# Turning the compression's cache pages in 32x32 blocks on VectorE instead of on TensorE

**Profiler page.** How to read it: one execution, slowest core, us unless ns; L and a number is a source line. 1 busy time by engine, 2 the same in 40 slices (tenths; PEclk the granted TensorE clock), 3 DMA queues, 4 the chain that set the end, 5 groups by cost and what they waited for, 6 DMA issues and landing times.

```text
span 1339.4 us, 26276 instructions
## 1 busy us (share of the span) xinstructions
PE 1268.5 (95%) x10116; PEld 1015.5 (76%) x10116; DVE 765.4 (57%) x1644; ACT 331.0 (25%) x819; POOL 250.5 (19%) x327
## 2 busy tenths in 40 slices
PE   7998898988999999999999999998889899999998
PEld 4454576756888888799999975565545579999998
DVE  1903745585667672377777428656434318768744
ACT  2123634432343321110000001347633311000000
POOL 1103000054332420112111011034023121112100
PEclk9998999999999999999999999999899999999999
DMA  8337798885645754335444532552056654444451
GB/s 285 139 107 269 248 324 291 279 284 204 227 166 173 260 202 154 126 126 173 142 138 139 195 126 70 189 157 87 18 172 222 220 188 158 158 141 155 130 174 36
DMA packets 151070, 236.11 MB, mean 176 GB/s; under 512 B 10626, under 2 KB 113282, under 8 KB 150530
## 3 DMA queue, kind: packets, MB, share of 16 engines
q1 hardware_dynamic: 138914, 203.09, 45.8%
q0 software_dynamic: 7872, 29.26, 6.4%
q10 hardware_dynamic: 4160, 2.10, 0.5%
HBM read 229.09 MB, written 13.64 MB: 181 GB/s over the span
## 4 chain that ended last, share of the span: by engine, by line
PE 84%; DVE 7%; ACT 3%; issue 2%; DMA 2%; SPq 1%; POOL 0%; POOLq 0%; ACTq 0%; DVEq 0%
PE ps L826 20%; PE ps L605 12%; PE ps L854 11%; PE ps L565 11%; PE ps L921 9%; PE ps L792 5%; PE ps L804 2%; PE ps L716 2%; PE ps L1087 2%; PE ps L611 2%; ACT big L1232 2%; PE ps L768 2%; PE ps L1128 1%; DMA ring<-in_cache_kv 1%; DMA ring<-in_w_in 1%
## 5 line engine op out<-in xcount | busy, mean ns | idle before, releaser
L605 PE MATMUL ps<-ring,xT 128*128 128x512 f32 (+1 forms) x384 | 158.6, 568 | 0.7 <-DMA ring<-in_w_in 0.7
L565 PE MATMUL ps<-ct,ring 128*128 128x128 f32 x960 | 139.9, 282 | 19.7 <-DMA ring<-in_cache_kv 4.7
L565 PEld LDWEIGHTS ps<-ct,ring 128*128 128x128 f32 x960 | 107.2, 142 | 60.4 <-issue 35.3
L921 PE MATMUL ps<-big,proj 128*128 128x168 f32 (+1 forms) x896 | 140.2, 310 | 1.7 <-DVE big L1944 1.7
L921 PEld LDWEIGHTS ps<-big,proj 128*128 128x128 f32 x896 | 131.3, 192 | 4.8 <-issue 4.3
L605 PEld LDWEIGHTS ps<-ring,xT 128*128 128x128 f32 x384 | 69.3, 190 | 78.1 <-issue 76.7
L826 PE MATMUL ps<-kT,proj 128*128 128x144 f32 x960 | 124.1, 286 | 0.0
L826 PEld LDWEIGHTS ps<-kT,proj 128*128 128x128 f32 x960 | 120.3, 190 | 0.0
L1232 ACT ACTIVATE big<-ps 128x512 f32<-128x512 f32 (+2 forms) x158 | 84.4, 552 | 104.7 <-PE ps L565 103.7
L2248 POOL TENSOR_TENSOR big<-rows 128x576 f32<-128x576 f32 x22 | 51.0, 2316 | 261.5 <-DVE rows L1840 228.1
L826 PE MATMUL ps<-xT,ring 128*128 128x144 f32 x640 | 84.9, 286 | 0.0
(11 more groups left out here) (312 smaller groups left out, 2112.6 us busy)
## 6 DMA issues: line engine op xcount, KB each, us to landing
ring<-in_cache_kv SPq DMA_DIRECT2D x128, 512.0 KB, 5.8
ring<-in_w_gu SPq DMA_DIRECT2D x44, 1024.0 KB, 7.7
ring<-in_w_in SPq DMA_DIRECT2D x11, 2048.0 KB, 7.9
ring<-in_w_down SPq DMA_DIRECT2D x16, 1408.0 KB, 6.3
ring<-in_cache_kv SPq DMA_DIRECT2D x128, 128.0 KB, 3.3
ring<-in_cache_kv POOLq DMA_DIRECT2D x128, 128.0 KB, 3.3
ring<-in_w_out SPq DMA_DIRECT2D x4, 2048.0 KB, 10.2
ring<-in_state_win SPq DMA_DIRECT2D x16, 512.0 KB, 5.3
```

The lines of the kernel that those rows point to most:

```text
L565: return nc.tensor.transpose(out, in_, C("ident", 0, rows, rows))
L605: last = mm(ps[b + t][:, 0:w], xT[:, k, t * P:(t + 1) * P], src[:, k, :], start=k == 0, stop=k == KD - 1)
L921: last = mm(cmp_out(u, si, n), w, XS[(4 * kp + si) % XB][:, o, 0:n], start=o == 0, stop=o == 7)
```

**Starting point.**

- measured time, median of 3: 1341.48 us (1340.06 to 1346.12)
- span of the profiled execution: 1339.4 us
- TensorE matmul busy in it: 1268.5 us (95%)
- VectorE busy: 765.4 us (57%)
- ScalarE busy: 331.0 us (25%)
- GpSimd busy: 250.5 us (19%)
- compression's products, first to last start: 294.5 to 525.8 us

**Task.**

```python
def compress_blocks(x, pe, w1, w2):            # x: (B, Tk, 4 heads, 64)
    B, Tk, H, D = x.shape
    r = CMP_BLOCK // CMP_STRIDE                # 32 // 16
    c = x.reshape(B, Tk // CMP_STRIDE, CMP_STRIDE, H, D)
    n_cmp = Tk // CMP_STRIDE - r + 1
    blocks = jnp.concatenate([c[:, j:j + n_cmp] for j in range(r)], axis=2)
    blocks = blocks + pe[None, None, :, None, :]
    flat = jnp.moveaxis(blocks, 3, 2).reshape(B, n_cmp, H, CMP_BLOCK * D)   # rows of 2048
    return jax.nn.silu(flat @ w1) @ w2         # w1: 2048 x 256, w2: 256 x 64
# k_cmp = compress_blocks(kv[:, :, 0], ...), v_cmp = compress_blocks(kv[:, :, 1], ...)
# cmp_start = arange(n_cmp) * 16; kv of past positions comes through the page table
```

**Patch.** VectorE transposes 32x32 blocks straight from the ring slot into KR, two pages (512 columns) in one instruction and eight instructions a pass; TensorE's 256 transposing matmuls and the 256 copies out of PSUM (128 on ScalarE, 128 on VectorE) are gone. A block transpose keeps each group of 32 partitions where it is, so the page transfers now place position `16*y + x` of a page on partition `8*x + y`: each group of 32 partitions then holds four positions of all eight chunks. The order of the 2048 rows of w1 (and of the position embedding) is permuted on the host to match what then stands in KR; the sums, the products and their shapes stay. The ring slot is now freed by VectorE's eighth turn, and the sums wait for the new semaphore `c_t`.

```diff
+        w1_q = cmp_w1q[0].rearrange("k (i p) n -> p k i n", p=P)     # used for the cached part's weights
...
-                entry, when = (("cmp", step[1]), k_p[1], 8 * (step[1] + 1)), at[("turned", step[1], 7)]
+                entry, when = (("cmp", step[1]), c_t, 8 * (step[1] + 1)), at[("turned", step[1], 7)]
...
+        def by_position(src):
+            return src.rearrange("g (y x) n -> x (g y) n", x=16)
...  SyncE's page loads; GpSimd's are changed in the same way
-                        src = c[page(sp, b, pg), :, part, :].rearrange("g s n -> (g s) n")
+                        src = c[page(sp, b, pg), :, part, :]
+                        if kind == "cmp":
+                            src = by_position(src)
...  TensorE
-            def turn_cmp(kp, g):
-                b2, i2, half = g // 4, g // 2 % 2, g % 2
-                if g == 0:
-                    cmp_src[0] = take(pe, "cmp", kp)
-                ...
-                if 8 * kp + g >= 2:
-                    pe.wait_ge(k_a[1], 8 * kp + g - 1)
-                    pe.wait_ge(k_d[1], 8 * kp + g - 1)
-                for r in range(4):
-                    a = (b2 * NPG + half * 4 + r) * KVW + i2 * P
-                    last = turn(ps[6 - 2 * half][:, r * P:(r + 1) * P], cmp_src[0][:, a:a + P])
-                last.then_inc(k_p[1], 1)
...  ScalarE
-            def keep_cmp(kp, g):
-                ...
-                x = ps[6 - 2 * half][0:64, :].rearrange("p (n o r) -> p n o r", o=8, r=2)
-                for par in range(2):
-                    last = copy(KR[b2][par * 64:par * 64 + 64, 2 * i2, :, 32 * half:32 * half + 32],
-                                x[:, :, :, par].rearrange("p n o -> p o n"))
-                last.then_inc(k_a[1], 1)
...  VectorE
-            def keep_cmp(kp, g):     # as ScalarE's, for partitions 64 to 127 of PSUM
+            def turn_pages(kp, g):
+                b2, r = g // 4, 2 * (g % 4)
+                if g == 0:
+                    cmp_src[0] = take(dve, "cmp", kp)
+                if kp >= 1 and g % 4 == 0:
+                    dve.wait_ge((c_x, c_g)[b2], 4 * kp)
+                a = (b2 * NPG + r) * KVW
+                v.transpose(KR[b2][:, :, :, 8 * r:8 * r + 16].rearrange("p h o (r y) -> p r (h o) y", r=2),
+                            cmp_src[0][:, a:a + 2 * KVW].rearrange("p (r n) -> p r n", r=2)).then_inc(c_t, 1)
...  sum_chunks (VectorE); sum_second (GpSimd) waits for c_t 8 * kp + 8 in the same way
-                dve.wait_ge(k_a[1], 8 * kp + 4)
-                dve.wait_ge(k_d[1], 8 * kp + 4)
+                dve.wait_ge(c_t, 8 * kp + 4)
...  on the host
+    pe = np.asarray(inputs["cmp_pe"])[0].reshape(2, 2, 4, 4, 2, 32).transpose(0, 1, 4, 3, 2, 5).reshape(2, 16, P)
+    w1 = np.asarray(inputs["cmp_w1"]).reshape(1, 2, 2, 4, 4, 2, 32, CH).transpose(0, 1, 2, 5, 4, 3, 6, 7)
+    arrays["cmp_w1q"] = np.ascontiguousarray(w1.reshape(1, 2, 2048, CH))
```

More of the change, by code:

```diff
@@ L105, in trunk @@
 def trunk(nc, off, x_prompt, x_sample, cache_kv0, cache_kv1, state_win, page_table, w_in0, w_out0, w_in1, w_out1,
-          cmp_w1, cmp_w2, w_gu, w_down, consts, gcol, grow, pecol,
+          cmp_w1, cmp_w2, w_gu, w_down, consts, gcol, grow, pecol, cmp_w1q,
           y_prompt, y_sample, kv0_prompt, kv0_sample, kv1_prompt, kv1_sample, win_prompt, win_sample, gate_scratch):
@@ L240, in trunk @@
         c_g = sem("cmp_second_data_summed")
+        c_t = sem("cmp_pages_turned")
         p_h, p_he, p_w, p_we = (sem(n) for n in ("pcmp_hidden", "pcmp_silu", "pcmp_out", "pcmp_kept"))
@@ L492, in _ @@
                         sp.dma_start(proj[:, t, 0:8 * CH].rearrange("p (i n) -> p i n", n=CH),
-                                     w1_h[:, 0, 8 * t:8 * t + 8, :]).then_inc(s_w1, 16)
+                                     w1_q[:, 0, 8 * t:8 * t + 8, :]).then_inc(s_w1, 16)
                     continue
@@ L542, in _ @@
                         c, b, pg, part = src
-                        src = c[page(sp, b, pg), :, part, :].rearrange("g s n -> (g s) n")
+                        src = c[page(sp, b, pg), :, part, :]
+                        if kind == "cmp":
+                            src = by_position(src)
+                        else:
+                            src = src.rearrange("g s n -> (g s) n")
                     sp.dma_start(dst, src).then_inc(s_slot[s], 16)
@@ L879, in second @@
                 last.then_inc(c_w, 1)
-            cmp_src = [None]
-            def turn_cmp(kp, g):
-                b2, i2, half = g // 4, g // 2 % 2, g % 2
-                if g == 0:
-                    cmp_src[0] = take(pe, "cmp", kp)
-                if 8 * kp + g == 1:
-                    pe.wait_ge(r_ps[0], 6)
-                    pe.wait_ge(r_sg, 6)
-                if 8 * kp + g >= 2:
-                    pe.wait_ge(k_a[1], 8 * kp + g - 1)
-                    pe.wait_ge(k_d[1], 8 * kp + g - 1)
-                for r in range(4):
-                    a = (b2 * NPG + half * 4 + r) * KVW + i2 * P
-                    last = turn(ps[6 - 2 * half][:, r * P:(r + 1) * P], cmp_src[0][:, a:a + P])
-                last.then_inc(k_p[1], 1)
             def product(i, part):
@@ L1163, in _ @@
                         fill(ps[6], 7)
-                    turn_cmp(*step[1:])
                 elif step[0] == "second":
@@ L1171, in _ @@
             pe.wait_ge(c_we, NB - 1)
-            pe.wait_ge(k_a[1], 64)
             project_out(0)
@@ L1427, in load_value_block @@
                 act.dma_start(R[:, 1 - t, 0:8 * P].rearrange("p (i n) -> p i n", n=P),
-                              w1_h[:, 1, 8 * t:8 * t + 8, 0:P]).then_inc(s_w1, 16)
+                              w1_q[:, 1, 8 * t:8 * t + 8, 0:P]).then_inc(s_w1, 16)
             def load_second_half():
@@ L1434, in load_second_half @@
                     act.dma_start(proj[:, t, 0:8 * CH].rearrange("p (i n) -> p i n", n=CH)[:, :, 0:P],
-                                  w1_h[:, 1, 8 * t:8 * t + 8, P:2 * P]).then_inc(s_w2, 16)
+                                  w1_q[:, 1, 8 * t:8 * t + 8, P:2 * P]).then_inc(s_w2, 16)
             def silu_cmp(u):
@@ L1536, in _ @@
                     keep_o(0, step[1])
-                elif step[0] == "turned":
-                    keep_cmp(*step[1:])
                 elif step[0] == "product" and step[2] == 1:
@@ L1597, in _ @@
             chained = [0]
+            cmp_src = [None]
             def link(ins):
@@ L1917, in ffn @@
                     add_down(cg)
-            def keep_cmp(kp, g):
-                b2, i2, half = g // 4, g // 2 % 2, g % 2
-                dve.wait_ge(k_p[1], 8 * kp + g + 1)
+            def turn_pages(kp, g):
+                b2, r = g // 4, 2 * (g % 4)
+                if g == 0:
+                    cmp_src[0] = take(dve, "cmp", kp)
                 if kp >= 1 and g % 4 == 0:
                     dve.wait_ge((c_x, c_g)[b2], 4 * kp)
[L1924 to L1928, removed]
+                a = (b2 * NPG + r) * KVW
+                v.transpose(KR[b2][:, :, :, 8 * r:8 * r + 16].rearrange("p h o (r y) -> p r (h o) y", r=2),
+                            cmp_src[0][:, a:a + 2 * KVW].rearrange("p (r n) -> p r n", r=2)).then_inc(c_t, 1)
             def sum_chunks(kp, si):
                 s, p, k = PRODUCTS[si], kp % 4, kp // 4
-                dve.wait_ge(k_a[1], 8 * kp + 4)
-                dve.wait_ge(k_d[1], 8 * kp + 4)
+                dve.wait_ge(c_t, 8 * kp + 4)
                 before = 4 * kp + si - XB
@@ L2162, in _ @@
                 elif step[0] == "turned":
-                    keep_cmp(*step[1:])
+                    turn_pages(*step[1:])
                 elif step[0] == "sums":
@@ L2227, in sum_second @@
             def sum_second(kp):
-                pool.wait_ge(k_a[1], 8 * kp + 8)
-                pool.wait_ge(k_d[1], 8 * kp + 8)
+                pool.wait_ge(c_t, 8 * kp + 8)
                 for si in range(4):
@@ L2276, in _ @@
                 for dst, (c, b, pg, part) in page_jobs_cmp(ring[:, place[name], :], name[1], 1):
-                    pool.dma_start(dst, c[page(pool, b, pg), :, part, :].rearrange("g s n -> (g s) n")).then_inc(s_half[place[name]], 16)
+                    pool.dma_start(dst, by_position(c[page(pool, b, pg), :, part, :])).then_inc(s_half[place[name]], 16)
                 if name[1] >= 1:
@@ L2348 @@
     arrays["grow"] = np.ascontiguousarray(np.broadcast_to(np.concatenate([np.asarray(a) for a in r])[None, :], (P, 6 * HD)))
-    pe = np.asarray(inputs["cmp_pe"])[0].reshape(2, 16, P)
+    pe = np.asarray(inputs["cmp_pe"])[0].reshape(2, 2, 4, 4, 2, 32).transpose(0, 1, 4, 3, 2, 5).reshape(2, 16, P)
     arrays["pecol"] = np.ascontiguousarray(pe.transpose(2, 0, 1).reshape(P, 32))
+    w1 = np.asarray(inputs["cmp_w1"]).reshape(1, 2, 2, 4, 4, 2, 32, CH).transpose(0, 1, 2, 5, 4, 3, 6, 7)
+    arrays["cmp_w1q"] = np.ascontiguousarray(w1.reshape(1, 2, 2048, CH))
     args = [nc.dram_tensor("in_" + n, a.shape, mybir.dt.from_np(a.dtype), kind="ExternalInput").ap() for n, a in arrays.items()]
```

**Predicted.** The prediction took TensorE to bound the compression's products: 1341.5 us, less 24.6 for turns between products, less 1 ahead of them, plus 2 of new waits, gave about 1317 us, between 1304 and 1331 us.

**Outcome.** The kernel now needs 0.79% less time.

The change makes the kernel faster, by a third to two fifths of what was forecast: 1333.2 us (median of 5 runs, 1328.82 to 1335.27) against 1341.48 us before. The medians lie 8.3 us apart. The ratio taken over all runs of both kernels is 0.9921, with a 95% interval of 0.9897 to 0.9944, which is 10.6 us less. 24.5 us were forecast.

A forecast was written before the change was run, and what follows sets the result against it.

The forecast's parts named there:

- TensorE sets the time: In the 231 us of the compression's products, TensorE is busy 58.95 and 59.24 us of two 60 us stretches.
- a turn costs it 0.44 us: Four transposing matmuls cost TensorE 0.44 us; 56 of 64 such turns lie between products, 24.6 us, all on the path.
- VectorE can carry the turns: Per pass VectorE needs 7.2 us for turns, 7 for sums, about 4 for the rest, within TensorE's 23 us.
- the side on which the kernel would have ended near 1352 us: VectorE transposes of 2 us or more make a pass 27 us; chance 0.06 for slower by over 0.5%.
- move the same rows of 1 KB: Page transfers keep the same 1 KB rows; the sum held no cost for them, only a stage a tenth shorter.
- The DMA share: In the compression's products, the share would go from 0.67 to about 0.75, still below full.
- some 2 us: New waits before products, since VectorE and GpSimd would sit at about four fifths of the tempo.
- the clock stays full: TensorE's products and turns were priced at the full clock; the sum had no term for a lower one.
- One microsecond from the head: The first eight turns, ahead of the products, where page loads and VectorE's sums end the waits, were counted as 1 us saved.
- The sum itself: Over the whole kernel, 1341.5 - 24.6 - 1 + 2, given as about 1317 us.

**Why the prediction was right in its direction and wrong in its size.**

**The main cause.** The change was forecast at 1317 us, 24.5 us less, and gained 8.3 us by the medians, 10.6 us by the ratio. Of the 14 to 16 us that are missing, some 6 to 10 us, the largest part that the runs single out, are the price of the new row order in the page transfers, which the forecast had put at nothing. With that order alone in the old kernel, TensorE still turning, the time rose by the factor 1.0074 [1.0047, 1.0102], 9.9 us. With the plain order in the changed kernel it was 1325.7 us instead of 1333.2 us, and the ratio to the old one 0.9876 [0.9842, 0.991] instead of 0.9921 [0.9897, 0.9944]; these two intervals overlap a little, from 0.9897 to 0.991. Loaded with page reads alone (one execution), the DMA engines needed 17% more packet time for the same bytes (22.7 against 19.4 us on average for 6.29 MB), and each issue on SyncE took 0.545 us instead of 0.333 us. With plain rows the kernel still stays 8.7 us above 1317 us; what the runs show of that rest is told below.

**That TensorE sets the time and that a turn costs it 0.44 us: right.** The forecast took 56 turns out of the products for 24.6 us. With plain rows, turned by VectorE, the products took 209.0 us instead of 231.4 us, 22.4 us less. That is near what the forecast's price gives: 24.6 us, less 5.9 us of new waits for transfers, and 3.0 us more for the waits for copies of turned pages, which left with the turns.

**That VectorE can carry the turns: right.** I estimated 0.7 to 1.1 us for a transpose of 512 columns; it took 0.68 us, just below that and about as much as a copy of 512 columns out of PSUM in the same kernel (0.69 us). Whether the 32-byte runs on the output cost anything was not tested apart. The page "Vector Engine (DVE) Microarchitecture Reference" of the Trainium skill, "The reshape front-end and per-opcode configuration", says that the transposing mode sustains one element per cycle and lane; the trace agrees in so far as the transpose is no slower than that copy. No turn by VectorE held back a product, and the side on which the kernel would have ended near 1352 us, a transpose of 2 us or more, did not come about.

**That the transfers "move the same rows of 1 KB", so that the new order costs nothing: wrong, and this is the step that failed.** The rows are the same, but not the order in which they are read, and that order costs the 6 to 10 us above. The DMA share was forecast to go from 0.67 to 0.75, by an eighth; over the products it went from 0.61 to 0.71, by a sixth. The forecast of this average was thus not far off, but it says nothing about when one load lands. Between 283 and 295 us, with the engines full in both and with not quite the same loads in flight, 343 GB/s became 275 GB/s. The sum had "some 2 us" of new waits, for VectorE and GpSimd; no wait for these came up, but the waits for transfers inside the products went from 3.9 to 12.7 us, 8.8 us more. TensorE waits there for the first layer's values, which do not belong to the change at all: their load shares the ring and the DMA engines with the slowed page loads. The section "Issuing engines are not separate DMA queues" of the Trainium skill's page "DMA: Bandwidth & Descriptors" says that loads of all issuing engines run on the same 16 DMA engines and interleave; that fits the value load at the head, which landed 5.0 us later although its own rows kept their order. Its last part was issued some 1.7 us later and was 11.8 us under way instead of 8.5 us.

**That the clock stays full: a term that was missing.** The forecast priced TensorE's work at the full clock. Behind waits of 3.3 to 3.8 us inside the products three value steps ran at a granted clock of 0.53 to 0.57 and took 3.23, 3.57 and 3.27 us instead of 1.92 us each, 4.3 us more together, in the changed kernel. The kernel before had one such place, eight products in 2.44 instead of 1.32 us at 0.51. At the head, behind 14.5 idle microseconds, the value step lost 1.7 us and the first 48 products 0.8 us.

**One microsecond from the head: wrong.** I took the eight turns ahead of the products for time that could be saved. They filled a wait: the value step behind them needs a load that lands at 290.9 us before and at 291.3 us with plain rows, turns or not. With the turns gone TensorE sits idle for 9.4 us (plain rows) or 14.5 us (placed), the granted clock falls to 0.50, and the products start at 294.83 or 299.47 us instead of 294.54 us. About a microsecond was there to be had, since the first products before stood 1.72 us waiting for VectorE's sums; with plain rows these were ready sooner, but the value step took 3.64 us instead of 1.92 us at half the clock. With placed rows the head lost 4.9 us.

**The sum itself.** Its terms, 1341.5 - 24.6 - 1 + 2, give 1317.9 us and not 1317 us, which changes nothing above.

**The rival that fell.** That VectorE frees the ring slot too late, since its eighth turn waits behind a copy for TensorE, sounded right: that copy can be seen waiting 8.8 us in one pass and 12.4 us in another, with the eighth turn behind it. With the copy moved behind the turn the ratio was 0.9936 [0.9917, 0.9954], no better than 0.9921, and the wait for values 28.9 us instead of 27.1 us.

**What stays open.** In the two traces 4.6 us of the 12.5 us gained by the end of the products are lost again in the second layer's prompt attention, at a granted clock of 0.79 to 0.87 where the kernel before had 1.00 and 0.85. From the output projection to the end the kernel before and that with plain rows take 813.5 and 812.7 us, the changed one and the other three that compute the whole, all with placed rows, 817.9 to 818.2 us. The traced execution with plain rows was the shortest of five (1318.18 us, mean granted clock 0.988); the other four took 7.5 to 10.5 us longer at 0.981 to 0.982, and no trace shows where. Whether the change brings the loss in the second layer about or the traces fell so by chance is therefore not settled, and with it a part of the 8.7 us that the kernel with plain rows stays above the forecast. Nor is it settled why the DMA engines carry the placed order more slowly; only the order differs, and reading 64 positions apart cost less than 16 apart (20.8 against 22.7 us of packet time, plain 19.4 us). How the price splits between slower carrying and slower issue is open too.

**What to carry to other kernels.**

When a layout is moved into a transfer to save engine work, price the transfer: the same bytes and row lengths in another order of rows are another transfer, and a phase of such loads alone, run both ways under full load, tells the price. Work that leaves the busiest engine may have covered a wait for a load; look, for each such piece, at when the data of the next piece lands. An average DMA share does not tell whether a stage can be shortened by its compute alone: here it was 0.61 over the products, with stretches at 1.0, and even with the rows in plain order taking out the turns brought 5.9 us of new waits for transfers. A short wait can cost more than its length: here the fallen clock behind three waits of 10.4 us together took another 4.3 us.

**What the runs showed of the hardware that was not expected.**

- Page loads of 128 rows of 1 KB, read 16 positions (64 KB) apart: 22.3 to 23.0 us of packet time for 6.29 MB at a DMA share of 0.88, against 19.0 to 19.7 us in plain order at 0.80 to 0.87; no difference (7.1 us for 2.10 MB) at a share of a third.
- The issue of such a load takes 0.545 us on SyncE and 0.550 us on ScalarE instead of 0.333 and 0.339 us, and 0.518 us on GpSimd, where the plain one takes 0.536 us.
- VectorE turns 128x512 float32 numbers in 32x32 blocks in 0.68 us, with the output in runs of 8. The page "VectorE: DVE Perf Modes" of the Trainium skill, "The three transpose paths", gives 311 ns for 128x128 bf16; an instruction here turns four times as many numbers of float32 in 0.68 us, which is 0.17 us per 128x128, and for this shape the measurement decides. No run here times 128x128 bf16.
- After 14.5 us without a matmul the granted clock was at 0.50 (1.2 GHz), and the value step took 3.64 us instead of 1.92 us. In the steps behind waits of 3.3 to 3.8 us it was 0.53 to 0.57, and they took 3.2 to 3.6 us; behind a wait of 2.2 us it was 1.00, and in the kernel before it was 0.51 behind one of 1.9 us.
